# Token sums at another address, and VectorE subtractions over two granules in the down projections

**Profile.** How to read it: one execution, slowest core, us unless ns; L and a number is a source line. 1 busy time by engine, 2 the same in 40 slices (tenths; PEclk the granted TensorE clock), 3 DMA queues, 4 the chain that set the end, 5 groups by cost and what they waited for, 6 DMA issues and landing times.

```text
span 2089.5 us, 38857 instructions
## 1 busy us (share of the span) xinstructions
PE 2083.9 (100%) x14522; PEld 1922.5 (92%) x14522; DVE 1522.7 (73%) x2701; ACT 1225.1 (59%) x2220; POOL 2.7 (0%) x12
## 2 busy tenths in 40 slices
PE   9999999999999999999999999999999999999999
PEld 8999889999999998888888888899999999988887
DVE  5767777767666679888756558767766676688888
ACT  5655566556555555665656666566555565555654
POOL 0000000000000000000000000000000000000000
PEclk9999999999999999999999999999999999999999
DMA  9655666555665555556554454746665556565554
GB/s 351 235 171 167 211 218 215 186 197 181 201 200 185 197 181 202 194 189 222 193 170 156 169 180 167 255 152 192 201 197 186 200 181 201 179 203 183 201 202 161
DMA packets 201630, 408.96 MB, mean 196 GB/s; under 512 B 7616, under 2 KB 9152, under 8 KB 200768
## 3 DMA queue, kind: packets, MB, share of 16 engines
q1 hardware_dynamic: 201392, 407.45, 57.8%
q10 hardware_dynamic: 144, 0.26, 0.0%
HBM read 404.53 MB, written 3.15 MB: 195 GB/s over the span
## 4 chain that ended last, share of the span: by engine, by line
PE 99%; DVE 1%; DMA 0%; SPq 0%; ACT 0%; issue 0%
PE acc L1773 32%; PE acc L1775 32%; PE acc L1774 32%; PE acc L2095 0%; DMA head_first<-in_first 0%; PE acc L2069 0%; PE acc L1886 0%; PE acc L1953 0%; PE acc L1938 0%; PE acc L2119 0%; PE acc L1879 0%; PE acc L2127 0%; DVE x_tok L1744 0%; PE acc L1965 0%; SPq L532 0%; DVE x_tok L1749 0%
## 5 line engine op out<-in xcount | busy, mean ns | idle before, releaser
L1063 DVE TENSOR_TENSOR w_lo<-raw,w_hi 128x512 fp32r<-128x512 f32 x1330 | 881.4, 686 | 411.6 <-ACT w_hi L631 406.7
L631 ACT ACTIVATE w_hi<-raw 128x512 fp32r<-128x512 f32 x1330 | 811.8, 630 | 545.9 <-PE acc L1775 531.3
L1773 PE MATMUL acc<-ffn_xT,w_hi 128*128 128x256 f32 x2920 | 806.9, 276 | 0.0
L1774 PE MATMUL acc<-ffn_xT,w_hi 128*128 128x256 f32 x2920 | 806.0, 276 | 0.0
L1775 PE MATMUL acc<-ffn_xT,w_lo 128*128 128x256 f32 x2920 | 806.0, 276 | 0.0
L1774 PEld LDWEIGHTS acc<-ffn_xT,w_hi 128*128 128x128 f32 x2920 | 548.2, 188 | 0.2
L1773 PEld LDWEIGHTS acc<-ffn_xT,w_hi 128*128 128x128 f32 x2920 | 548.2, 188 | 0.2
L1775 PEld LDWEIGHTS acc<-ffn_xT,w_lo 128*128 128x128 f32 x2920 | 548.1, 188 | 0.0
L1774 PE MATMUL acc<-w_lo,ffn_act 128*128 128x512 f32 (+1 forms) x642 | 235.4, 367 | 0.0
L1773 PE MATMUL acc<-w_hi,ffn_act 128*128 128x512 f32 (+1 forms) x642 | 235.3, 366 | 0.0
L1775 PE MATMUL acc<-w_hi,ffn_act 128*128 128x512 f32 (+1 forms) x642 | 235.1, 366 | 0.0
(11 more groups left out here) (294 smaller groups left out, 1954.7 us busy)
## 6 DMA issues: line engine op xcount, KB each, us to landing
raw<-in_ffn_w_up SPq DMA_DIRECT2D x172, 1024.0 KB, 5.1
raw<-in_ffn_w_down SPq DMA_DIRECT2D x88, 1024.0 KB, 5.1
raw<-in_diff_w_in SPq DMA_DIRECT2D x38, 1024.0 KB, 5.3
raw<-in_w_out SPq DMA_DIRECT2D x32, 1024.0 KB, 5.1
raw<-in_pool_w_in SPq DMA_DIRECT2D x16, 1024.0 KB, 5.2
raw<-in_mem_w_kv SPq DMA_DIRECT2D x12, 1024.0 KB, 12.0
next_from_raw<-in_ffn_w_up SPq DMA_DIRECT2D x4, 1024.0 KB, 10.4
head_first<-in_first SPq DMA_DIRECT2D x5, 768.0 KB, 11.1
```

Source lines behind the costliest of these rows:

```text
L631: nc.scalar.activation(hi, raw_place(st, c, k, j), ACT.Copy).then_inc(hi_made, 1)
L1063: nc.vector.tensor_tensor(lo, raw_place(st, c, k, j), hi.bitcast(F32), ALU.subtract).then_inc(lo_made, 1)
L1773: pe.matmul(out, w[0], x[0], start=start, stop=False, skip_group_check=True)
L1774: pe.matmul(out, w[0], x[1], start=False, stop=False, skip_group_check=True)
```

**Timings so far.**

- time, median of 3 runs: 2092.5 us (2091.29 to 2093.23)
- the profiled execution's own time: 2091.67 us
- its span in the profile: 2089.5 us
- TensorE matmul (PE) busy: 2083.9 us (100%)
- TensorE weight load (PEld) busy: 1922.5 us (92%)
- VectorE (DVE) busy: 1522.7 us (73%)
- ScalarE (ACT) busy: 1225.1 us (59%)
- chain of work that ended last: PE 99%, DVE 1%
- granted TensorE clock: 1.0 of full speed

**Reference program.**

```python
def _conv_ffn(x, w_up, conv_w, conv_b, w_down):
    S = x.shape[1]
    h = x @ w_up
    hp = jnp.pad(h, ((0, 0), (CONV_WIDTH - 1, 0), (0, 0)))
    hc = conv_b + sum(conv_w[kk] * hp[:, kk:kk + S] for kk in range(CONV_WIDTH))
    gate = hc[..., :D_FF]
    up = hc[..., D_FF:]
    return (jax.nn.silu(gate) * up) @ w_down
```

**Patch.**

`pair_x` loses the margin of 16 f32 ahead of it, so it starts at 128 modulo 256 bytes instead of 192. In the down projections' chunks 1 to 3, VectorE makes two neighbouring granules (or units) of `w_lo` by one instruction where both lie side by side in the buffer; that instruction waits for both rounded granules and raises `lo_made` by two at its end. Pieces 0 to 3 of chunk 0, which go through the same `lo_piece`, do so too. Of the seven units 0 to 6 of a paired piece, 1 and 2, 3 and 4, 5 and 6 go together. In chunks 1 to 3 three units of piece 1 now stand ahead of `resid_out` instead of four.

```diff
+UNIT_TWOS = (1, 3, 5)
...
-    _, pair_x = region("pairs", [margin, ("x", [P, len(PAIR_SUM), len(PAIRED), 2, 2, P], F32R)])
+    pair_x, = region("pairs", [("x", [P, len(PAIR_SUM), len(PAIRED), 2, 2, P], F32R)])
...
+        def wide(st, c, k, j):
+
+            return is_held(st, c, k) or is_head(st, c, k) or st.split_at(c, k, j) < HALVES * PIECE - 1
...
+        def lo_two(st, c, k, j):
+
+            dve.wait_ge(hi_made, st.granule(c, k, j) + 2)
+            hi, lo = two_places(st, c, k, j)
+            src = next_raw[:, PIECE * k + j:PIECE * k + j + 2, :] if is_head(st, c, k) else raw[:, k % SLOTS, j * CHUNK:(j + 2) * CHUNK].rearrange("p (a n) -> p a n", a=2)
+            nc.vector.tensor_tensor(lo, src, hi.bitcast(F32), ALU.subtract).then_inc(lo_made, 2)
+
+        def lo_four(st, c, k):
+
+            steps = 3 if k + 1 < st.pieces and is_paired(st, c, k + 1) else 0
+            j = step = 0
+            while j < PIECE:
+                if j + 1 < PIECE and wide(st, c, k, j):
+                    lo_two(st, c, k, j)
+                    j += 2
+                else:
+                    lo_granule(st, c, k, j)
+                    j += 1
+                if step < steps:
+                    sum_weights(st, c, k + 1, step)
+                    step += 1
+            while step < steps:
+                sum_weights(st, c, k + 1, step)
+                step += 1
...
+        def lo_two_units(st, c, k, i):
+
+            dve.wait_ge(hi_made, st.granule(c, k, i) + 2)
+            hi, lo = (x.rearrange("p u (q n) -> p u q n", q=2) for x in two_places(st, c, k, i))
+            if UNITS[i] in BLOCK_OF:
+                src = blocks(k, BLOCK_OF[UNITS[i]], BLOCK_OF[UNITS[i]] + 2).rearrange("p q a n -> p a q n")
+            else:
+                src = conv[:, SUM_OF[UNITS[i]] // 2, :, :].rearrange("p u (q n) -> p u q n", q=2)
+            nc.vector.tensor_tensor(lo, src, hi.bitcast(F32), ALU.subtract).then_inc(lo_made, 2)
+
+        def lo_units(st, c, k, start, end):
+
+            i = start
+            while i < end:
+                if i in UNIT_TWOS and i + 1 < end and wide(st, c, k, i):
+                    lo_two_units(st, c, k, i)
+                    i += 2
+                else:
+                    lo_unit(st, c, k, i)
+                    i += 1
...
         def lo_piece(st, c, k):
             if is_paired(st, c, k):
-                for i in range(len(UNITS)):
-                    lo_unit(st, c, k, i)
-                return
-            for j in range(PIECE):
-                lo_granule(st, c, k, j)
-                if k + 1 < st.pieces and is_paired(st, c, k + 1) and j < 3:
-                    sum_weights(st, c, k + 1, j)
+                lo_units(st, c, k, 0, len(UNITS))
+            elif st in s_down:
+                lo_four(st, c, k)
+            else:
+                for j in range(PIECE):
+                    lo_granule(st, c, k, j)
...
             lo_piece(st, c, 0)
-            for i in range(PIECE):
-                lo_unit(st, c, 1, i)
+            lo_units(st, c, 1, 0, 3)
             resid_out(st, c - 1)
-            for i in range(PIECE, len(UNITS)):
-                lo_unit(st, c, 1, i)
+            lo_units(st, c, 1, 3, len(UNITS))
```

More of the change, by code:

```diff
@@ L1063, in lo_granule, with two_places @@
             nc.vector.tensor_tensor(lo, raw_place(st, c, k, j), hi.bitcast(F32), ALU.subtract).then_inc(lo_made, 1)
+        def wide(st, c, k, j):
+            return is_held(st, c, k) or is_head(st, c, k) or st.split_at(c, k, j) < HALVES * PIECE - 1
+        def two_places(st, c, k, j):
+            if is_head(st, c, k):
+                at, hi, lo = PIECE * k + j, next_hi, next_lo
+            elif is_held(st, c, k):
+                at, hi, lo = j, held_hi, held_lo
+            else:
+                at, hi, lo = st.split_at(c, k, j), w_hi, w_lo
+            return hi[:, at:at + 2, :], lo[:, at:at + 2, :]
+        def lo_two(st, c, k, j):
[19 more added lines that the diff above has]
+                step += 1
         def lo_unit(st, c, k, i):
```

**Predicted.** The prediction took TensorE to bound the kernel where the change acts. It counted 0 us for the later first granules and a 1.1 us loss for the address, and forecast 2093.2 us, range 2088.0 to 2095.5.

**Effect.** Change in run time: -0.15%.

| | before | after |
|---|---|---|
| time, median of 22 runs each | 2092.48 us | 2088.89 us |
| the profiled execution's own time | 2091.67 us | 2088.65 us |
| its span | 2089.5 us | 2086.7 us |
| PE busy | 2083.9 us | 2080.7 us |
| DVE busy, instructions | 1522.7 us, 2701 | 1510.3 us, 2547 |

The ratio of after to before is 0.9985, with a 95% interval of 0.9979 to 0.9991; between the medians lie 3.6 us.

What follows compares the result with a forecast made beforehand.

Steps and rivals of the forecast that it cites:

- the sign: Token-sum matmuls in the down projections: stationary at 128, moving at 192 makes each 2 ns dearer, 552 x 2 ns = 1.1 us lost.
- strongest rival: 256-wide token-sum matmuls gain the whole 7 ns from 64 bytes' distance, ending at 2088.6 us; chance of faster 0.11.
- The bound on the size: Token-sum matmuls in the down projections: alignment is worth up to 7 ns each, 552 x 7 ns = 3.9 us.
- TensorE bounds the stage: Chunks 1 to 3 of the first down projection: no TensorE wait listed; ScalarE waits 28.7 us for it in paired units.
- VectorE's saved time: Down projections' fused subtractions: about 0.16 us per pair leaves VectorE, an engine that already waits.
- the later first granule of a pair: Down projections: a pair's first granule comes about 1 us later; the lead was estimated to cover it, counted 0 us.

**Why the prediction was wrong about the direction.**

The main cause is the address alone. With nothing but the token sums moved from 192 to 128 modulo 256 bytes, the kernel took 2088.63 us against 2092.67 us; with nothing but the two-granule subtractions it took 2093.48 us, no gain. The 552 matmuls that have the token sums as stationary operand, the one that the weight load brings in, went from 120.0 to 113.3 ns from start to start: 552 x 6.7 ns = 3.7 us, beside the 3.6 us measured.

The step that failed is the sign. The prediction argued that stationary at 128 and moving at 192 is the opposite order to the up projections', looked for that order elsewhere, found it in the memory projection at 392 ns against 390 ns, and carried the 2 ns over as a loss of 1.1 us where 3.7 us were gained. Those matmuls are 512 columns wide, the changed ones 256. When the split weights were moved so that they started 64 bytes from the activations `act` instead of at the same residue, the 256-wide matmuls on `act` fell from 283 to 278 ns and the 512-wide ones on the same `act` rose from 390 to 395. The effect of the distance has the other sign at the other width, so a 512-wide row says nothing of a 256-wide one. The rows of the same width pointed the right way: 283 ns where both operands start at the same residue, 276 ns where they stand 64 bytes apart. At 64 bytes the order does not matter: with the weights 64 bytes above the tokens, the sums 64 below the weights, and the sums 64 above them, a 256-wide matmul cost 276 ns each time. The prediction had this as its strongest rival, with 2088.6 us, and forecast the other way. Its forecast of 2093.2 us is also not what its terms add up to: 2092.5 + 1.1 = 2093.6 us.

The bound on the size held. The prediction put the address at no more than the 7 ns between the 256-wide matmuls on the token sums and those of the up projections, 552 x 7 ns = 3.9 us.

It also held that TensorE bounds the stage and that VectorE's saved time is worth nothing there. That was so: with 12.4 us less of VectorE's work and the old address the kernel took 2093.48 us against 2092.67 us, as VectorE already waited for ScalarE and ScalarE for TensorE.

For the later first granule of a pair it counted 0 us, by the waits from 825 to 955 us. That stretch is chunks 1 and 2 of the first down projection and the start of chunk 3, not all of chunks 1 to 3. TensorE waits for nobody in that down projection after the change either. But in the last piece of the second one, at 2065 us, it came to wait 0.6 us: there one granule's subtraction took 0.69 us, and a pair's takes 1.22 us before either granule may be used. A wait there stands in all four traced kernels that have the two-granule subtractions (0.4 us with the weights moved, 0.6 us in the others) and in neither of the two without.

The Trainium skill, TensorE: Matmul & The Clock Gate, section Step-by-step: what each phase is for, says that loading the next tile's weights "doesn't steal SBUF read bandwidth from the running matmul". No run here measures that bandwidth. What the traces show is that the same matmuls, with the next load beside each, are 120.0 ns apart or 113.3 ns, by nothing but where the two operands start. What inside the chip makes the distance count was not tried, nor why the wide matmuls answer the other way.

**What to carry to other kernels.**

Where matmuls run back to back with a weight load each, look at the start addresses of the stationary and the moving operand modulo 256 bytes, and compare rows of exactly the same width before inferring anything: here the difference, 276 against 283 ns, stood in the mean durations of the groups and not in any wait. Change one operand's address by a margin and look at every group that reads it: moving the weights made one group on `act` cheaper and another dearer. The 12.4 us saved on VectorE, an engine that waits, were worth nothing here, and the longer instruction added a wait of 0.6 us in a short stretch that had none. A claim that no wait stands in the way has to be read over every stretch where the change acts, here both down projections to their ends.

**What the runs showed of the hardware.**

A 256-wide matmul with its own weight load took 113.3 ns from start to start when the operands' starts were 64 bytes apart modulo 256, and 120.0 ns when they coincided; at distances of 32 and 128 bytes the mean durations lay between (280 ns, with 276 and 283 at the ends). Moving the split weights alone from 192 to 128 modulo 256 bytes cost 81 us, 3.9% of the kernel, in a single run. At 512 columns the coinciding starts were the cheaper ones: 390 against 395 ns on the activations, and 389 against 391 ns in the mean on the memory tokens.
